# Differential attention heads handled in pairs between the projections of a two-block transformer kernel

## The edit

The heads form four pairs, at positions 10, 20, 30 and 40. At a pair's position TensorE does the values of the pair before and then the scores of the pair; the transposes stand eight positions later, the values ten, and the transposes back 24 (20 for the last pair). The two heads of a pair have separate score banks, (3, 4) and (5, 2), and a head's transposes go to its own first score bank. Bank 2 is so taken from the projections, which alternate between banks 0 and 1 in this stage; the last two use 4 and 2. VectorE and ScalarE get matching positions, the odd head of a pair one behind the even one, and the special cases at projections 20 to 22 are gone.

```diff
@@ -92,8 +92,11 @@
 META_AT = 34
 FOX_AT = [37 + 5 * (h // 2) for h in range(8)]
 SIG_AT = 60
-DIFF_AT = [6, 10, 14, 18, 24, 28, 34, 38]
-DIFF_AV = [7, 7, 9, 9, 9, 9, 9, 9]
+PAIR_AT = [10, 20, 30, 40]
+DIFF_AT = [PAIR_AT[h // 2] + h % 2 for h in range(8)]
+DIFF_AV = 10
+PAIR_TURN, PAIR_AV = 8, 10
+DIFF_BACK = lambda h: 24 if h < 6 else 20
 RET_AT = [64, 64, 66, 66]
 SILU_AT = [81 + 3 * m for m in range(8)]
 
@@ -254,8 +257,11 @@
         SB_A = lambda h: work[:, 2 * (h % 4), 0:418]
         SB_E = lambda h: work[:, 2 * (h % 4) + 1, 0:418]
         SB_CK = ((0, 0, 258), (114, 258, 402), (242, 402, 418))
-        B_S2, B_T2, B_O2 = (3, 4), 5, (6, 7)
-        RET_SUM = lambda h: bank[B_S2[0] if h % 2 else B_T2][:, 0:S]
+        B_S2, B_O2 = ((3, 4), (5, 2)), (6, 7)
+        B_T2 = lambda h: B_S2[h % 2][0]
+        B_RS = (3, 4)
+        RET_SUM = lambda h: bank[3 if h % 2 else 5][:, 0:S]
+        PROJ2_BANK = lambda t: {22: 4, 23: 2}.get(t, t % 2 if t < 22 else t % 3)
         VR_BANK = ((0, 1), (2, 5))
         W_OUT_BANK = lambda m: m if m < 7 else 4
 
@@ -666,22 +672,23 @@
                 e.wait_ge(*ev2(2 * h + 1))
                 if h == 0:
                     e.wait_ge(s_va, 10)
+                elif h == 1:
+                    e.wait_ge(s_ln, 5)
                 else:
-                    e.wait_ge(s_dm, 5 * (h - 1) + 4)
+                    e.wait_ge(s_dm, 5 * (h - 2) + 4)
+                    e.wait_ge(s_dc, h - 1)
                 for c in range(2):
                     q = qk[64 * c:64 * c + 64, h, 0:S]
                     k = qk[64 * c:64 * c + 64, 8 + h, 0:S]
-                    s = bank[B_S2[c]]
+                    s = bank[B_S2[h % 2][c]]
                     mm(s[:, 0:128], q[:, 0:128], k[:, 0:128], True, False)
                     t = mm(s[:, 128:384], q[:, 128:S], k[:, 0:S], False, True)
                     t.then_inc(s_ds, 1)
 
             def diff_turn(h):
                 ee = work[:, 4 * (h % 2), 0:384]
-                tb_ = bank[B_T2]
+                tb_ = bank[B_T2(h)]
                 e.wait_ge(s_dn, 6 * h + 6)
-                if h:
-                    e.wait_ge(s_dc, h)
                 e.transpose(tb_[:, 0:128], ee[:, 0:128], ident)
                 e.transpose(tb_[:, 128:256], ee[:, 128:256], ident)
                 e.transpose(tb_[:, 256:384], ee[:, 256:384], ident).then_inc(s_dt, 1)
@@ -710,10 +717,10 @@
                 e.transpose(o[:, S + 128:2 * S], qk[:, h, 128:S], ident).then_inc(s_dbk, 1)
 
             def ret_scores(h):
-                s = bank[B_S2[h % 2]]
+                s = bank[B_RS[h % 2]]
                 e.wait_ge(*ev2(23))
                 if h < 2:
-                    e.wait_ge(s_dm, 5 * 7 + 4)
+                    e.wait_ge(s_dc, 8)
                 else:
                     e.wait_ge(s_rp, h - 1)
                 mm(s[:, 0:256], KR(h)[:, 0:128], QR(h), True, False)
@@ -743,16 +750,17 @@
                 mm(RET_SUM(h), ones, qk[:, 8 + 2 * h, 0:S], True, True).then_inc(s_rss, 1)
 
             def pump2(p):
-                for h in range(8):
-                    j = p - DIFF_AT[h]
-                    if j == 0:
-                        diff_scores(h)
-                    elif j == 5:
-                        diff_turn(h)
-                    elif j == DIFF_AV[h]:
-                        diff_av(h)
-                    elif j == DIFF_AV[h] + 13:
-                        diff_back(h)
+                for n in range(4):
+                    j = p - PAIR_AT[n]
+                    for h in (2 * n, 2 * n + 1):
+                        if j == 0:
+                            diff_scores(h)
+                        elif j == PAIR_TURN:
+                            diff_turn(h)
+                        elif j == PAIR_AV:
+                            diff_av(h)
+                        elif j == DIFF_BACK(h):
+                            diff_back(h)
                 for h in range(4):
                     j = p - RET_AT[h]
                     if j == 0:
@@ -763,18 +771,20 @@
                         ret_sum(h)
 
             def proj2(t, i, p):
-                if t == 2:
-                    e.wait_ge(s_ln, 5)
-                elif t >= 3:
+                if 2 <= t < 22:
+                    e.wait_ge(*ev2(t - 2))
+                elif t < 24 and t >= 22:
+                    e.wait_ge(s_dm, 5 * (t - 16) + 4)
+                elif t >= 28:
                     e.wait_ge(*ev2(t - 3))
-                tile(i, bank[t % 3][:, 0:S], A2[0], A2[1], range(KT), mid=lambda: pump2(p)).then_inc(s_blk, 1)
+                tile(i, bank[PROJ2_BANK(t)][:, 0:S], A2[0], A2[1], range(KT), mid=lambda: pump2(p)).then_inc(s_blk, 1)
                 pump2(p + 1)
 
             for t in range(24):
                 proj2(t, B_QK2 + t, 2 * t)
             for r in range(2):
                 if r == 0:
-                    e.wait_ge(*ev2(22))
+                    e.wait_ge(*ev2(21))
                 else:
                     e.wait_ge(*ev2(23))
                     e.wait_ge(s_dc, 8)
@@ -1154,7 +1164,7 @@
                 e.wait_ge(s_dt, h + 1)
                 if h >= 2:
                     e.wait_ge(s_do, h - 1)
-                e.activation(work[:, 4 * (h % 2) + 3, 0:384], bank[B_T2][:, 0:384], ACT.Copy).then_inc(s_dc, 1)
+                e.activation(work[:, 4 * (h % 2) + 3, 0:384], bank[B_T2(h)][:, 0:384], ACT.Copy).then_inc(s_dc, 1)
 
             def diff_square(h):
                 e.wait_ge(s_dx, h + 1)
@@ -1205,20 +1215,20 @@
             def pump2(p):
                 for h in range(8):
                     j = p - DIFF_AT[h]
-                    a = j - DIFF_AV[h]
+                    a = j - DIFF_AV
                     if j == 0:
                         diff_slope(h)
                     elif j == 2:
                         diff_exp(h)
-                    elif j == 5 and h < 7:
+                    elif j == PAIR_TURN - h % 2:
                         diff_copy(h)
-                    elif a == (0 if h == 6 else 2):
+                    elif a == 2:
                         diff_square(h)
                     elif a == 4:
                         diff_logs(h)
                     elif a == 5:
                         diff_root(h)
-                    elif a == 14:
+                    elif j == DIFF_BACK(h) + 1:
                         diff_hi(h)
                 for h in range(4):
                     j = p - RET_AT[h]
@@ -1244,10 +1254,6 @@
                 pump2(p)
                 if t > 36:
                     gate2_sigmoid(t - 37)
-                if t == 21:
-
-                    hi_to(i + 5)
-                    diff_copy(7)
                 pump2(p + 1)
 
             for t in range(24):
@@ -1775,7 +1781,7 @@
                 for c in range(2):
                     e.wait_ge(s_ds, 2 * h + c + 1)
                     for j, (a, b) in enumerate(DK):
-                        e.tensor_tensor_reduce(work[:, 4 * par + c, a:b], bank[B_S2[c]][:, a:b], bias[:, a:b], 1.0, NEG,
+                        e.tensor_tensor_reduce(work[:, 4 * par + c, a:b], bank[B_S2[par][c]][:, a:b], bias[:, a:b], 1.0, NEG,
                                                ALU.add, ALU.max, mx[:, 2 * c + j:2 * c + j + 1]).then_inc(s_dm, 1)
                 e.wait_ge(s_dm, 5 * h + 4)
                 e.tensor_scalar(nb, mx, -1.0, None, ALU.mult).then_inc(s_dm, 1)
@@ -1827,7 +1833,7 @@
                     e.wait_ge(s_ro, h - 1)
                 else:
                     e.wait_ge(s_dt, 8)
-                e.tensor_tensor(work[:, 4 * par, 0:384], bank[B_S2[par]][:, 0:384], decay[:, h, :], ALU.mult).then_inc(s_rp, 1)
+                e.tensor_tensor(work[:, 4 * par, 0:384], bank[B_RS[par]][:, 0:384], decay[:, h, :], ALU.mult).then_inc(s_rp, 1)
 
             def ret_copy(h):
                 e.wait_ge(s_ro, h + 1)
@@ -1863,18 +1869,18 @@
             def pump2(p):
                 for h in range(8):
                     j = p - DIFF_AT[h]
-                    a = j - DIFF_AV[h]
+                    a = j - DIFF_AV
                     if j == 1:
                         diff_max(h)
-                    elif j == 3:
+                    elif j == 3 + h % 2:
                         diff_combine(h)
-                    elif a == (0 if h == 6 else 1):
+                    elif a == 1:
                         diff_clamp(h)
                     elif a == 3:
                         diff_parts(h)
                     elif a == 6:
                         diff_scale(h)
-                    elif a == 15:
+                    elif j == DIFF_BACK(h) + 2:
                         diff_lo(h)
                 for h in range(4):
                     j = p - RET_AT[h]
@@ -1895,13 +1901,9 @@
 
             def proj2(t, i, p):
 
-
-                if not 20 <= t <= 22:
-                    lo_to(i + 4)
+                lo_to(i + 4)
                 pump2(p)
-                if t in (20, 22):
-                    pump2(p + 1)
-                o = bank[t % 3][:, 0:S]
+                o = bank[PROJ2_BANK(t)][:, 0:S]
```

(7 more changed lines are left out.)

## The computation

```python
h = rms_norm_2(x, g_mix[i])
proj = h @ w_in[i]
qa, ka, va, qr, kr, vr, gr, gate_a, gate_r = jnp.split(proj, split_idx, axis=-1)
...
# diff_attention, per block of 128 queries, d = 64, H = 8, two maps c per head
s = jnp.einsum('bqhcd,bkhcd->bhcqk', qb, k).astype(jnp.float32) * scale
...
logits = jnp.where(dist >= 0, s - slopes * dist, -jnp.inf)
probs = jax.nn.softmax(logits, axis=-1)
a = probs[:, :, 0] - lam * probs[:, :, 1]
return jnp.einsum('bhqk,bkhe->bqhe', a.astype(v.dtype), v)
...
ya = (rms_norm_2(ya, g_diff_sub[i]) * (1.0 - lam_init)).reshape(B, S, DIFF_V_W)
```

## Where the time went without the edit

| | |
|---|---|
| median of three runs | 905.82 us |
| the profiled execution | 906.36 us, span 905.1 us |
| TensorE busy | 894.3 us, 99%, 7084 matmuls |
| weight loads busy | 861.3 us, 95% |
| VectorE busy | 671.2 us, 74% |
| ScalarE busy | 473.7 us, 52% |
| GpSimd busy | 61.0 us, 7% |
| chain that ended last | TensorE 95%, VectorE 2%, ScalarE 1%, DMA 1% |
| mean granted clock | 0.997 |

### One profiled run, no edit

How to read it: one execution, slowest core, us unless ns; L and a number is a source line. 1 busy time by engine, 2 the same in 40 slices (tenths; PEclk the granted TensorE clock), 3 DMA queues, 4 the chain that set the end, 5 groups by cost and what they waited for, 6 DMA issues and landing times.

```text
span 905.1 us, 17635 instructions
## 1 busy us (share of the span) xinstructions
PE 894.3 (99%) x7084; PEld 861.3 (95%) x7084; DVE 671.2 (74%) x1204; ACT 473.7 (52%) x860; POOL 61.0 (7%) x137
## 2 busy tenths in 40 slices
PE   9999999999999999999999999999999999999996
PEld 7899999999999999997999989999999999999995
DVE  7776676778988878889789867786767666666666
ACT  5366355555655545466466644554345544444457
POOL 7023100120000000000000000000102000000000
PEclk9999999999999999999999999999999999999998
DMA  8544443645555556555644363666646666666551
GB/s 312 167 157 119 142 138 118 180 148 173 164 184 189 187 173 201 182 179 176 195 147 145 117 211 96 190 186 181 186 143 191 202 213 186 187 186 187 187 163 46
DMA packets 42544, 154.67 MB, mean 171 GB/s; under 512 B 4704, under 2 KB 5216, under 8 KB 42336
## 3 DMA queue, kind: packets, MB, share of 16 engines
q1 hardware_dynamic: 42320, 153.29, 55.1%
q10 hardware_dynamic: 144, 0.26, 0.1%
HBM read 152.48 MB, written 1.05 MB: 170 GB/s over the span
## 4 chain that ended last, share of the span: by engine, by line
PE 95%; DVE 2%; ACT 1%; DMA 1%; issue 0%; SPq 0%; ACTq 0%
PE bank L291 94%; DMA xc<-in_xT 1%; DVE wl L1374 1%; DVE va L1989 0%; ACT xnh L896 0%; PE bank L844 0%; DVE va L1992 0%; PE bank L472 0%; DVE work L1539 0%; ACT L1347 0%; ACT va L1323 0%; ACT wh L882 0%; PE bank L709 0%; PE bank L686 0%; PE bank L473 0%
## 5 line engine op out<-in xcount | busy, mean ns | idle before, releaser
L1374 DVE TENSOR_TENSOR wl<-raw,wh 128x1024 fp32r<-128x1024 f32 x282 | 348.3, 1243 | 100.1 <-ACT wh L882 98.2
L882 ACT ACTIVATE wh<-raw 128x1024 fp32r<-128x1024 f32 x247 | 258.2, 1053 | 150.3 <-PE bank L291 143.7
L291 PE MATMUL bank<-a2h,wh 128*128 128x256 f32 x880 | 248.8, 284 | 0.0
L291 PE MATMUL bank<-a2h,wl 128*128 128x256 f32 x880 | 246.0, 280 | 0.0
L291 PE MATMUL bank<-a2l,wh 128*128 128x256 f32 x880 | 244.0, 280 | 0.0
L291 PE MATMUL bank<-a1h,wh 128*128 128x258 f32 (+1 forms) x736 | 208.2, 284 | 0.7 <-issue 0.6
L291 PE MATMUL bank<-a1h,wl 128*128 128x258 f32 (+1 forms) x736 | 206.1, 281 | 0.0
L291 PE MATMUL bank<-a1l,wh 128*128 128x258 f32 (+1 forms) x736 | 203.5, 282 | 0.0
L291 PEld LDWEIGHTS bank<-a2h,wh 128*128 128x128 f32 x880 | 165.8, 188 | 2.9 <-issue 2.7
L291 PEld LDWEIGHTS bank<-a2h,wl 128*128 128x128 f32 x880 | 165.7, 188 | 0.0
L291 PEld LDWEIGHTS bank<-a2l,wh 128*128 128x128 f32 x880 | 164.7, 188 | 0.1
(11 more groups left out here) (274 smaller groups left out, 1076.1 us busy)
## 6 DMA issues: line engine op xcount, KB each, us to landing
raw<-in_wts SPq DMA_DIRECT2D x284, 512.0 KB, 3.7
csb<-in_cst SPq DMA_DIRECT2D x1, 1364.0 KB, 9.2
xc<-in_xT SPq DMA_DIRECT2D x1, 816.0 KB, 7.3
va<-in_gfin SPq DMA_DIRECT2D x1, 512.0 KB, 4.6
out<-va SPq DMA_DIRECT2D x1, 512.0 KB, 2.6
xc<-in_xT SPq DMA_DIRECT2D x1, 276.0 KB, 4.2
va<-in_pT SPq DMA_DIRECT2D x1, 256.0 KB, 3.9
out<-va ACTq DMA_DIRECT2D x1, 256.0 KB, 2.6
```

What stands on the lines that cost most here:

```text
L291: return e.matmul(o, lhsT, rhs, start=start, stop=stop, skip_group_check=True)
L882: e.activation(wh[:, i % NHL, :], raw[:, i % NRAW, :], ACT.Copy).then_inc(s_hi, 1)
L1374: e.tensor_tensor(lo, src, hi.bitcast(F32), ALU.subtract).then_inc(s_lo, 1)
```

## A guess before measuring

The prediction took TensorE to bound the kernel in this stage. Cheaper score groups save 1.6 us, about 1 us of stalls is given back; likeliest 905.3 us, range 903.6 to 907.6 us.

## Measured

About level: a run takes 0.41% more time than it did.

The changed kernel takes 909.82 us, the median of five runs (909.27 to 910.37), against 905.45 us for the kernel before on the same chip: 1.0041 times the time, interval 1.003 to 1.0051. The ratio is worked out over all runs; the quotient of the two medians is 1.0048. It is slower, by 4.4 us of the medians; the two profiled executions, 909.27 and 906.36 us, lie 2.9 us apart.

A forecast was written before the change was run, and what follows sets the result against it.

The forecast's parts named there:

- TensorE bounds the stage and the change removes no work: Over the 24 projections TensorE never stands still; regrouping the small matmuls can save only what a switch costs.
- Four groups of scores instead of eight save 1.6 us: On TensorE, going in and out of a score group costs some 0.4 us; 4 x 0.4 = 1.6 us saved.
- Values and transposes gain nothing by being moved: On TensorE nine such matmuls take 1.00 us net, 0.11 us each, alone or joined; moving them saves nothing.
- About 1 us of stops, given back from the saving: TensorE stalls of about 1 us, mostly in the second and third pair, taken from the 1.6 us saved.
- The burst: VectorE's work after a pair's scores: about 5.2 us, then 4.4 us; 9.6 us against 8.5 us of three projections.
- Two banks as the place where lateness turns into stops: With two projection banks, an eviction over one projection late stops TensorE, which three banks hid.
- adverse case: VectorE bursts meet in every pair: 1.5 to 2 us of stall each, 6 us less 1.6 us, 910 us.

## Afterwards

### Why the prediction was wrong

The prediction was 905.3 us, between 903.6 and 907.6 us, with a chance of 0.75 for a time within 0.3% of before and 0.15 for a slower one. Measured were 909.82 us against 905.45, 1.0041 times (1.003 to 1.0051).

**TensorE bounds the stage and the change removes no work: right.** In the profiled executions TensorE is busy for 893.8 us, against 894.3 before; what was added is time in which it stands.

**Four groups of scores instead of eight save 1.6 us: right in kind, too large in size.** By the distances of starts, a pair's joined groups are 0.27 to 0.29 us cheaper, not 0.4 us, which makes 1.1 us in all. From the first projection to the retention scores 1.3 us came back in the changed kernel; another 0.6 us came back in a later stretch that holds no work of the heads. With a third bank and with the maxima moved earlier, which leaves 0.38 us of stops, the paired order took 904.84 us against 906.31, 0.999 times (0.9981 to 0.9999). So the saving is there, and it is small.

**Values and transposes gain nothing by being moved: right.** Twelve matmuls of values take 1.43 us to the first score, 0.11 us each and 0.1 us for going over to the scores.

**About 1 us of stops, given back from the saving: this is the step that failed.** The burst itself was sized well. Forecast were 9.6 us of VectorE work behind a pair's scores, up to the second eviction after them, against 8.5 us of three projections. Measured were 9.14 us for that work (472.37 to 481.51 us), and 9.48 us with the eviction that VectorE did first. But that sum gives 1.1 us of lateness for each pair, and the prediction charged about 1 us for all four; the first stops behind the first three pairs alone came to 0.43, 1.29 and 0.89 us. And the sum closed there. It left out that the odd head's combination comes after it: another round of residual, combination and eviction, about 3.9 us (481.09 to 484.99), longer than a projection, so that VectorE catches up only at the next long group of matmuls. It left out the transposes too, which wait for that combination. The stops came to 0.43 us in the first pair, 1.65 in the second, 1.64 in the third and 0.91 in the fourth, 4.63 us instead of 1. The second and third pair came out at the 1.5 to 2 us that the prediction kept for its adverse case. That case, 910 us, comes near the measured time partly by luck: it had 6 us of stops less a saving of 1.6 us, where the traces show 4.6 us less 1.9 us, of which 0.6 us is not the heads'.

**Two banks as the place where lateness turns into stops: half right.** The prediction held that a late eviction stops TensorE with two banks and is hidden by three. Two banks with the heads in the old order cost nothing (1.0001 times, 0.9992 to 1.001): there evictions end at least 0.39 us ahead of the projection two later. With a third bank given back to the paired order, the kernel still took 908.84 us (1.003 times, 1.002 to 1.0041); TensorE then stood 3.60 us at the odd heads' transposes instead of 4.63 us in all. Three banks hide the late evictions here, and not the late combinations behind them.

**The main cause** is the order of VectorE's work around a pair. It stands idle for 3.6 us while TensorE runs a projection lengthened by values and scores, because the maxima of scores that are already there stand behind that projection's eviction; then two heads' maxima and combinations come in one row, within three projections that hold no other matmuls and give it no slack. Moving only the maxima ahead of that eviction, with two banks kept, took the kernel from 1.0041 to 1.0003 times the time before (0.9994 to 1.0012), with 1.43 us of stops left of 4.63. What stays open is 0.6 us of the 1.9 us regained: the shorter steps, 117.3 instead of 118.7 ns, in the later stretch without work of the heads.

### What to carry to other kernels

When steps of several heads are joined to save switches on the busiest engine, follow the engine that serves it through the whole row of work that the joining makes, up to the point where it is idle again, and charge each thing the busiest engine waits for on the way, not the first alone. An average load of 88% says little if the helper idles before the row; look in its timeline for work whose input is ready but that stands behind a wait in its order, and move that first. A bank more only passes lateness on to the next consumer if the work behind it is as late.

### What the runs showed of the hardware

A stop of TensorE costs more than the idle time that the profile lists. After the five stops at projections the second matmul starts 0.22 or 0.23 us after the first instead of 0.12, and after the one at transposes 0.16 us instead of 0.11; the rest of the difference lies in the records, which last 0.28 us where starts are 0.12 us apart, so that a stop shows only from where the record before it ends. The six stops of the changed kernel add up to 4.63 us by their starts; the list of waits has five of them, with 3.0 us.

A group of 64-row score matmuls starts 0.21 us behind the projection's last matmul, where the 128-row values and transposes start 0.11 to 0.12 us behind it; the same 0.1 us shows between values and scores. In the kernel before, the load of the first values' weights starts at 475.01 us, 0.12 us ahead of its matmul, and that of the first scores' weights at 504.08 us, together with its matmul. The Trainium skill, "TensorE: Matmul & The Clock Gate", section "Step-by-step: what each phase is for", says that weight loads are pulled ahead of running matmuls when the row groups don't conflict or the load goes to the background buffer; the trace agrees as far as the values' load runs ahead and the scores' load does not. Whether the rows that the loads take are the reason, or the change from 128-row to 64-row matmuls itself, no run here tells apart.
